# A router whose norm is applied behind its products, and expert sums and first turns moved between the units of an up-projection

## What was changed

In the router PE multiplies and transposes `xg`, x times the gain, as it becomes ready in pairs, half of it made by ACT and half by DVE behind the additions (`out_to_router`). The router's weights are now the stationary operand and the 256 tokens the moving one; the logits come out as 8x256 and are turned by two small transposes. The norm is summed in columns meanwhile (one number for each token on its partition, `rcol`), and is applied where the logits and the rows leave PSUM, as a scale for each partition; the rows leave in two halves. Both halves of the tokens are ranked at once. `places` is written in two halves; the gates and the overflow flag are formed in the course of the gather. The gather does the high parts of two steps and then their low parts. `iota` counts from 1, so that no subtraction is needed for the slots. One `take()` of DVE moves from the mixer's end to the gather's end.

In the experts the first turn stands after the second unit of up(1); quarters 2 and 3 of an expert's sums stand behind the first and the second unit of the up-projection after next (`n % GE == 2`); the last expert's last unit does bank 0 first, and its output is copied, subtracted and scattered in halves.

The diff, without the declarations of semaphores and what is said above; its parts are marked by engine:

```diff
# ScalarE
+                gain = norm_gain(3)
+                take()
...
+                    if j == 2:
+                        take()
+                    x_pair(3, j)
+                    square(j)
+                    act.activation(xg[:, 2 * j, :], xT[:, 2 * j, :], ACT.Copy, scale=gain(2 * j)).then_inc(gained_act, 1)
+
+            def router():
+
+                after(logits_done)
+                act.activation(rs[0:NE, :], PS[0:NE, 0, 0:S], ACT.Copy).then_inc(logits_out, 1)
+                after(summed)
+                act.activation(rcol[:, 0:NT], PS[:, 1, 0:NT], ACT.Sqrt, bias=epsc[:], scale=1.0 / D).then_inc(col_rooted, 1)
+                after(rows_done)
+                after(cols_ready)
+                token_rows(0)
+                ex = small[:, 32:48].rearrange("p (t e) -> p t e", t=NT)
+                after(logits_less)
+                act.activation(ex, ex, ACT.Exp).then_inc(logits_exped, 1)
+                token_rows(1)
+
+            def token_rows(t):
+                act.activation(rows_hi_T[:, t, :], banks(4 + 2 * t, 2), ACT.Copy, scale=rcol[:, t:t + 1]).then_inc(rows_hi, 1)
 
             def cum_exp():
...
+                        turn()
                     act.wait_ge(unit_used, used)
...
-                    if n % GE == GE - 1:
+                    if n == NG - 1:
+                        after(half_out)
+                        act.activation(ohi[:, 0:512], PS[:, 0, :], ACT.Copy).then_inc(out_hi, 1)
+                        act.wait_ge(unit_used, used)
+                        act.activation(ohi[:, 512:], PS[:, 1, :], ACT.Copy).then_inc(out_hi, 1)
...
-            root(SUMS)
-            C.next(h_scaled, 4)
-            after(logits_less)
-            ex = small[:, 32:48].rearrange("p (t e) -> p t e", t=NT)
-            act.activation(ex, ex, ACT.Exp).then_inc(logits_exped, 1)
-            after(rows_done)
-            act.activation(rows_hi_T[:].rearrange("p t d -> p (t d)"), banks(0, 4), ACT.Copy).then_inc(rows_hi, 1)
+            router()
...
# VectorE
+                gain = norm_gain(3)
+                take()
+                used = take()
+                for j in range(DK // 2):
+                    if j % 2:
+                        dve.wait_ge(unit_used, used + j // 2)
+                    else:
+                        after(bank_done)
+                    add_to_x(j)
+                    if j > 1:
+                        presum(j - 1)
+                    dve.wait_ge(x_added, 4 * 2 + j + 1)
+                    dve.tensor_scalar(xg[:, 2 * j + 1, :], xT[:, 2 * j + 1, :], gain(2 * j + 1), None,
+                                      ALU.mult).then_inc(gained_dve, 1)
+                presum(DK // 2 - 1)
+                presum_out()
...
+            def token_rows(t):
+                after(rows_hi)
+                dve.scalar_tensor_tensor(out=rows_lo_T[:, t, :], in0=banks(4 + 2 * t, 2), scalar=rcol[:, t:t + 1],
+                                         in1=rows_hi_T[:, t, :].bitcast(F32), op0=ALU.mult,
+                                         op1=ALU.subtract).then_inc(rows_ready, 1)
...
+                rb = vx[:, 72:80]
+                after(col_rooted)
+                dve.reciprocal(rcol[:, 0:NT], rcol[:, 0:NT]).then_inc(cols_ready, 1)
+                dve.wait_ge(cols_ready, DEPTH + 1)
+                after(logits_turned)
+                for t in range(NT):
+                    ins = dve.scalar_tensor_tensor(out=lg[:, t, :], in0=PS[:, 2, t * NE:(t + 1) * NE],
+                                                   scalar=rcol[:, t:t + 1], in1=rb, op0=ALU.mult, op1=ALU.add)
+                ins.then_inc(logits_taken, 1)
...
+                mine = lg.unsqueeze(3).to_broadcast([P, NT, NE, NE])
+                other = lg.unsqueeze(2).to_broadcast([P, NT, NE, NE])
+                earlier = vx[:, 80:144].rearrange("p (e j) -> p e j", e=NE).unsqueeze(1).to_broadcast([P, NT, NE, NE])
+                dve.tensor_tensor(gt, other, mine, ALU.is_gt)
+                step(dve.tensor_tensor(eq, other, mine, ALU.is_equal))
+                step(dve.tensor_tensor(eq, eq, earlier, ALU.mult))
+                step(dve.tensor_tensor(gt, gt, eq, ALU.add))
...
+                token_rows(0)
+                after(slots_done)
+                cnt = PS[:, 3, 0:NT * NE].rearrange("p (t e) -> p t e", t=NT)
+                dve.tensor_tensor(slots.rearrange("p (t e) -> p t e", t=NT), cnt, rank, ALU.mult).then_inc(slots_shifted, 1)
+                after(slots_shifted)
...
+            def gating():
+                dve.tensor_scalar(overflow[:], most, float(P), None, ALU.is_gt).then_inc(flag_ready, 1)
                 after(logits_exped)
                 step(dve.tensor_tensor(ex, ex, rank, ALU.mult))
                 step(dve.tensor_reduce(m, ex, AX, ALU.add))
                 step(dve.reciprocal(m, m))
                 dve.tensor_tensor(ex, ex, m.unsqueeze(2).to_broadcast([P, NT, NE]), ALU.mult).then_inc(gates_ready, 1)
...
+                def place(es):
+                    shape = [P, NT, NE // 2, P]
+                    slot_of = sl.rearrange("p (t e) -> p t e", t=NT)[:, :, es]
+                    dve.tensor_tensor(places[:, :, es, :], iota[:].unsqueeze(1).unsqueeze(1).to_broadcast(shape),
+                                      slot_of.unsqueeze(3).to_broadcast(shape), ALU.is_equal).then_inc(places_ready, 1)
+
+                place(slice(0, 4))
                 if r == 0:
+                    after(totals_done)
+                    dve.tensor_reduce(most, PS[0:1, 1, 32:32 + NE], AX, ALU.max).then_inc(slots_ready, 1)
...
+                    token_rows(1)
...
+                    if i == 4:
+                        place(slice(4, 8))
+                    if i == 6 and r == 0:
+                        gating()
                     after(gathered)
...
+                if r == 0:
+                    take()
...
+                    e = n // GE
+                    for i in range(4):
+                        if n == 1 and i == 2:
+                            turn()
+                        if n % GE == 2 and n > GE and 1 <= i <= 2:
+                            expert_to_x(e - 1, 1 + i)
+                        if n or i < 3:
+                            used = take()
...
+                    if n == 0:
+                        take()
...
-                turn()
...
-                    if n % GE == 1 and n > 1:
-                        expert_to_x(n // GE - 1, 2)
-                        expert_to_x(n // GE - 1, 3)
...
-            inverse()
-            normed(3, False)
             router()
             routed(0)
+            dve.wait_ge(flag_ready, 1)
...
# TensorE
-                claim(4)
-                pe.wait_ge(h_scaled, C.now(h_scaled))
+                claim(0)
+                claim(4, 4)
+                for j in range(DK // 2):
+                    after(gained_act)
+                    after(gained_dve)
+                    for k in (2 * j, 2 * j + 1):
+                        ins = mm(PS[0:NE, 0, 0:S], wr[:, k, :], xg[:, k, :], k == 0, k == DK - 1)
+                    if j == DK // 2 - 1:
+                        ins.then_inc(logits_done, 1)
+                    for k in (2 * j, 2 * j + 1):
+                        for t in range(NT):
+                            ins = pe.transpose(banks(4, 4)[:, t * D + k * P:t * D + (k + 1) * P],
+                                               xg[:, k, t * P:(t + 1) * P], ident[:])
+                ins.then_inc(rows_done, 1)
+                empty(0, 1, logits_out)
+                empty(4, 2, rows_ready)
+                empty(6, 2, rows_ready)
+                claim(1)
+                C.next(squared, 4)
+                after(presummed)
                 for t in range(NT):
-                    for k in range(DK):
-                        ins = mm(PS[:, 4, t * NE:(t + 1) * NE], hT[:, k, t * P:(t + 1) * P], wr[:, k, :],
-                                 k == 0, k == DK - 1)
-                ins.then_inc(logits_done, 1)
...
+                    ins = mm(PS[:, 1, t:t + 1], hT[:, 0, t * P:(t + 1) * P], ones[:, 0:1], t == 0, True)
+                ins.then_inc(summed, 1)
+                empty(1, 1, col_rooted)
+                claim(2)
+                pe.wait_ge(logits_out, C.now(logits_out))
                 for t in range(NT):
...
+                    ins = pe.transpose(PS[:, 2, t * NE:(t + 1) * NE], rs[0:NE, t * P:(t + 1) * P], ident[0:NE, 0:NE])
+                ins.then_inc(logits_turned, 1)
...
+                ins.then_inc(slots_done, 1)
...
+                    ins = mm(PS[0:1, 1, 32:32 + NE], ones[:, 0:1], rank[:, t, :], t == 0, t == NT - 1)
+                ins.then_inc(totals_done, 1)
+                empty(1, 1, slots_ready)
+                pe.wait_ge(rows_hi, NT)
...
-                after(places_ready)
...
+                for n in range(0, 16, 2):
+                    if n % DK == 0:
+                        after(places_ready)
                     for j, src in enumerate((rows_hi_T, rows_lo_T)):
```

(86 more changed lines are left out.)

97 lines of the change are left out of this document (40 added, 57 removed).

## The computation

```python
h = rms_norm(x, norm_ffn[l])              # x * rsqrt(mean(x*x) + EPS) * gain
x = x + moe_swiglu(h, moe_router_w[j], moe_router_b[j], moe_w_gate[j], moe_w_up[j], moe_w_down[j])

def moe_swiglu(h, w_router, b_router, w_gate, w_up, w_down):
    t = h.reshape(B * S, D)
    logits = (t @ w_router) + b_router
    top_v, top_i = lax.top_k(logits, TOP_K)
    top_w = jax.nn.softmax(top_v, axis=-1)
    gates = sum(one_hot(top_i, N_EXPERTS) * top_w)
    for e in range(N_EXPERTS):             # swiglu: silu(t @ gate) * (t @ up) @ down, inner width 3584
        out = out + gates[:, e:e + 1] * swiglu(t, w_gate[e], w_up[e], w_down[e])
```

## The kernel as it stood

| | us |
|---|---|
| median of three runs (lowest, highest) | 2675.93 (2669.7, 2685.15) |
| the profiled execution's own time | 2669.63 |
| its span, first to last instruction | 2667.8 |
| PE busy | 2534.3 |
| DVE busy | 1919.3 |
| ACT busy | 1489.4 |

### Profiler output for the unedited kernel

The page is one execution under the profiler, slowest core; times in us unless marked ns, Lnnn a source line. Parts: engine busy times, 40 slices in busy tenths (PEclk is TensorE's granted clock), DMA queues, the critical chain, the costliest instruction groups (busy, mean ns, idle before and its releaser), DMA issues.

```text
span 2667.8 us, 38535 instructions
## 1 busy us (share of the span) xinstructions
PE 2534.3 (95%) x16700; PEld 2259.1 (85%) x16700; DVE 1919.3 (72%) x1702; ACT 1489.4 (56%) x1460; POOL 0.2 (0%) x4
## 2 busy tenths in 40 slices
PE   7989999988999999999999999899999999999998
PEld 6879999777787878787787877888999998899998
DVE  6666556665788888888888888746776575667655
ACT  5354345443676777676677767446544354465433
POOL 0000000000000000000000000000000000000000
PEclk9999999898999999999999999999999999999999
DMA  6225544221799989999998999432435443243452
GB/s 235 94 79 196 184 178 155 106 75 57 274 362 350 364 345 359 352 352 355 352 360 343 352 355 364 179 123 99 142 129 203 177 164 134 97 142 143 174 189 81
DMA packets 83451, 585.31 MB, mean 219 GB/s; under 512 B 9416, under 2 KB 11176, under 8 KB 12752
## 3 DMA queue, kind: packets, MB, share of 16 engines
q1 hardware_dynamic: 83280, 582.81, 58.8%
HBM read 581.72 MB, written 1.05 MB: 218 GB/s over the span
## 4 chain that ended last, share of the span: by engine, by line
PE 79%; DVE 12%; ACT 6%; issue 2%; DMA 1%; DVEq 0%; ACTq 0%
PE PS L1620 77%; DVE wlo L962 4%; ACT whi L526 3%; DMA raw<-in_wm 1%; PE PS L2096 1%; ACT pb L629 1%; ACT pt L643 1%; DVE hT L1011 1%; PE PS L1825 1%; DVE rstd L1003 1%; DVE pb L1130 0%; DVE stat L1118 0%; DVE pb L1112 0%; ACT hhi L553 0%; DVE hlo L978 0%
## 5 line engine op out<-in xcount | busy, mean ns | idle before, releaser
L962 DVE TENSOR_TENSOR wlo<-raw,whi 128x2048 fp32r<-128x2048 f32 x550 | 1258.1, 2290 | 409.1 <-ACT whi L526 399.4
L526 ACT ACTIVATE whi<-raw 128x2048 fp32r<-128x2048 f32 x550 | 1051.3, 1913 | 310.5 <-PE PS L1620 283.5
L1620 PE MATMUL PS<-hhi,whi 128*128 128x256 f32 x1984 | 573.4, 289 | 10.4 <-DVE wlo L962 3.8
L1620 PE MATMUL PS<-hlo,whi 128*128 128x256 f32 x1984 | 565.7, 285 | 0.0
L1620 PE MATMUL PS<-hhi,wlo 128*128 128x256 f32 x1984 | 565.5, 285 | 0.0
L1620 PEld LDWEIGHTS PS<-hhi,whi 128*128 128x128 f32 x1984 | 385.1, 194 | 25.4 <-issue 13.3
L1620 PEld LDWEIGHTS PS<-hlo,whi 128*128 128x128 f32 x1984 | 385.2, 194 | 0.2
L1620 PEld LDWEIGHTS PS<-hhi,wlo 128*128 128x128 f32 x1984 | 384.8, 194 | 0.0
L1620 PE MATMUL PS<-whi,xghi 128*128 128x512 f32 x896 | 360.5, 402 | 2.3 <-ACT pm L770 2.1
L1620 PE MATMUL PS<-wlo,xghi 128*128 128x512 f32 x896 | 355.7, 397 | 0.0
L1620 PE MATMUL PS<-whi,xglo 128*128 128x512 f32 x896 | 355.5, 397 | 0.0
(11 more groups left out here) (351 smaller groups left out, 3643.2 us busy)
## 6 DMA issues: line engine op xcount, KB each, us to landing
raw<-in_wm SPq DMA_DIRECT2D x336, 1024.0 KB, 5.5
raw<-in_ws SPq DMA_DIRECT2D x214, 1024.0 KB, 4.8
xT<-in_xT SPq DMA_DIRECT2D x4, 256.0 KB, 6.7
bsum<-in_bsum SPq DMA_DIRECT2D x1, 1024.0 KB
out_T<-hT SPq DMA_DIRECT2D x4, 256.0 KB, 2.5
lmask<-in_lmask SPq DMA_DIRECT2D x1, 512.0 KB
lbw<-in_lbw SPq DMA_DIRECT2D x1, 256.0 KB
tri<-in_tri SPq DMA_DIRECT2D x1, 256.0 KB
```

The lines of the kernel that those rows point to most:

```text
L526: act.activation(whi[s % SPLIT][:], raw[s % RAW][:], ACT.Copy).then_inc(hi_ready, 1)
L962: dve.tensor_tensor(wlo[s % SPLIT][:], raw[s % RAW][:], whi[s % SPLIT][:].bitcast(F32), ALU.subtract).then_inc(lo_ready, 1)
L1620: return pe.matmul(out, a, b, start=start, stop=stop, skip_group_check=True)
```

## A guess before measuring

TensorE, busy 95% of the span, bounds the kernel; only its waits and lower-clock time can be won. 14.0 + 2.4 + 9.5 + 0.5 = 26.4 us off the median 2675.93 gives 2649.5, range 2638 to 2664.

## Timing with the edit

Change in run time: -0.95%.

The changed kernel takes 2651.61 us (median of four runs, 2649.66 to 2653.26) against 2675.52 for the kernel before (four runs, 2669.7 to 2685.15): a ratio of 0.9905 with a 95% interval of 0.9881 to 0.993. Faster was forecast, at 2649.5; the time is 2.1 us above that and inside the range. Its profiled execution took 2652.36 us, with a span of 2650.6.

A forecast was written before the change was run, and what follows sets the result against it.

The forecast's parts named there:

- The router: From the mixer's last unit to the gather: the gather begins at 634.3 in place of 648.31, 14.0 us won.
- the counts: Prefix counts in the router, between the ranking and the last small step before `places`: 1.66 us, as in the old kernel.
- The first turn: Start of the experts: with the turn two units later, PE's 2.62 us wait for `mact` mostly goes; 2.4 us won.
- The boundaries: Turns between experts: PE's seven waits for DVE's additions to `xT` go, 9.5 us won; 4.8 if half return.
- The tail: Last expert's output, copied and subtracted in halves: the subtraction's first half ends sooner, 0.5 us won, between 0 and 1.
- Rival A: Expert boundaries: the wait comes back at the third sum or behind a weight split; 2659.0 us, chance 0.12.
- Rival B: Router: the lower clock takes hold of the new products and transposes, 5.1 us lost; 2654.6 us, chance 0.12.
- Rival C: Experts: weight loads become the pace, at 343 GB/s the stage takes 1027 us; slower, 2688.3 us, chance 0.05.
- Rival D: Router: no gain, since the gather waits for something late anyway (ACT's second copy or the sums); 2663.5 us, chance 0.05.

The follow-up runs named there:

- after_again: The changed kernel run again unchanged, for a second profile: 2647.85 us (five runs) against 2677.67 for the kernel before, ratio 0.9888.
- router_only: The changed router and gather with the old order of the experts: 2662.56 us against 2678.76 for the kernel before, ratio 0.9947.
- experts_only: The old router and gather with the new order of the experts: 2663.36 us, ratio 0.9955 to the kernel before.
- old_form_logits: The changed kernel with xg stationary again in the router: 32 passes of eight columns, no small transposes of the logits; a single time of 2653.84 us.
- filled_waits: The changed kernel with unread products put into PE's waits for the ranking, `places` and `pm`: 2643.99 us (four runs), ratio 0.9871 to the kernel before.

## Review

### Why the prediction was right, and where its sizes were off

**The router (14.0, measured 14.3).** The steps were right in kind, and each was near. By the starts of the rows above: sixteen passes of logits and sixteen transposes 638.52 - 632.43 = 6.09 (forecast 6.02); the sums 0.55 to the root (0.50); root and reciprocal 0.49 to the first step behind them (0.45); the ranking to the counts 642.06 - 639.56 = 2.50 (2.44); the last small steps and half of `places` 644.68 - 643.15 = 1.53 (1.49). The term that was mis-sized is the counts: I took the old 1.66, and it was 643.15 - 642.06 = 1.09. Two things were in the old number that are not in the new: its first 0.45, up to 641.36, in which PE still had the old transposes to finish, and the lower level, at which the six passes took 1.21 where they took 0.81 here. The counts gave 0.57, the others lost 0.26: 12.25 to the gather, against 12.56. The forecast let the gather begin at the lower level, and it does (0.50 from 643). ACT's table load, 1.28, was hidden as supposed (640.75 to 642.03).

**The first turn (2.4, measured 1.9).** The wait for the low part of the next unit came as forecast, 0.30 for the 0.2:

```profile
685.75 0.50 PE L1704 MATMUL PS<-whi,xghi 128*128 128x512 f32 x1 [0.30 <-DVE wlo L997]
```

What I did not count is the clock at the experts' start: behind the wait for `pm`, 2.1 us as before, the first units run at the lower level for 4.4 us where it was 3.6, which costs half of the 0.8. 2.62 - 0.30 - 0.4 = 1.9. That part belongs to the execution: in `after_again` only 3.4 us of the stretch were at the lower level, and it took 134.71, 2.35 less than before, nearly the 2.4 of the forecast.

**The boundaries (9.5, measured 11.8).** The mechanism was right and the size too small. The list of waits gave 9.5 for seven: five of 1.23, one of 1.41 and one of 1.91. The undisturbed distances between output copies fell by 1.47 each (124.45 to 122.98), 10.3 for seven, where seven undisturbed waits are listed with 8.6, as the repeat of the kernel before has them. A listed wait begins only at the modelled end of the product ahead, 0.28 behind its start, though products of its kind follow one another in 0.12; and the four transposes behind a wait are 0.06 longer. So the list says too little. The other 1.5 belong to the execution and not to the change. In the first profile of before two distances are 124.80 and 124.98, 0.9 more than the rest together, and its last boundary waited 0.7 longer than the rest. Late loads stand ahead of them: ACT waited for one, the splits behind it came late, and with them DVE's addition in the same queue:

```profile
1196.44 1.92 ACT L526 ACTIVATE whi<-raw 128x2048 fp32r<-128x2048 f32 x1 [1.61 <-DMA raw<-in_wm]
...
1204.06 0.66 PE L2096 MATMUL PS<-ident,mact 128*128 128x128 f32 x4 [1.41 <-DVE xT L1399]
```

In the repeat the distances are even, and there it is the slow last but one unit that costs 1.5. So that the sum of 9.5 came near 10.3 is in part luck: it had late loads in it.

**The tail (0.5, measured 1.4).** The wait for `olo` fell by 0.53 (2.72 to 2.19), as worked out. I left out two things behind it: the first two quarters of the scattered sums ran at the upper level, 0.12 for a pass in place of 0.21, behind the shorter wait, and the next block's first wait, for `ulo`, fell from 2.78 to 2.19. The latter seems to belong to the experts' half of the change (2.7 in `router_only`, 2.3 in `experts_only`), but it does not repeat closely: `after_again` has 2.57, and a tail of 8.10. Which step causes it is not shown.

**Rival A** needed a wait for `xT` at the third sum or late splits behind DVE's addition: there is no wait at a turn, and all distances are equal to 0.02 in the first profile (to 0.13 in the second). **Rival B** did not happen, but `old_form_logits` shows that its mechanism exists. **Rival C** is refuted for this pace: the experts' 352.3 MB in 986.8 us are 357 GB/s, PE lost 0.3 to weights, and ACT waited 15.3 us in 14 places for loads (690 to 1620 us), where it had waited 26.1 in 29. That difference is none of the change's: the repeats have 9.2 in 10 places (before) and 9.0 in 10 (changed). Little is held in reserve, though: experts that ran 2 us ahead met late loads in `filled_waits`. The moved bytes of the 40 slices of the changed kernel:

```profile
GB/s 236 96 80 176 190 182 153 96 96 48 297 361 354 367 353 362 361 356 358 358 358 358 364 354 350 159 128 105 149 129 191 191 160 128 107 132 144 175 191 80
```

The experts' slices lie at 350 to 367 GB/s. The Trainium skill's bound of 358 GB/s (DMA: Bandwidth & Descriptors, Where 436 GB/s comes from) is not passed by the mean, but it is by the highest slice, 367 over 66 us; so it does not hold strictly for this kernel on one core. **Rival D** is refuted by the 14.3.

**Why the sum fits less well than the time.** The stretch won 29.6, and the first medians differ by 23.9 only, the second pair's by 29.8. The two profiled executions show how that can be: their spans differ by 17.2, which is the 29.6 less 10.7 by which M came later (632.43 against 621.74) and less 1.7 behind N (986.7 against 985.0 us; between 984.4 and 987.2 in the eleven profiles, and not followed further). The runs without a profile don't show their M, so that it moved the medians too is likely and not shown. That the forecast of 2649.5 came within 2.1 us is thus in part luck: with 29.6 taken from the median of before it would have been 2646.3, and the nine runs of the changed kernel (2641.53 to 2653.64) lie on both sides of it.

### What to carry to other kernels

A wait that a list of idle times shows is better sized by a period of the loop in two traces than by its listed sum, which said 1.23 for an undisturbed wait where the period gave 1.47. When a stage is shortened, look at the granted clock of the stage behind it: here 0.8 us more at the lower level took back part of one gain, and a start that was 1.3 us later cost only 0.5 to 0.8. And where runs of one kernel spread by 10 us, find the stretch that spreads and compare the stretch that was changed by itself.

### What was not expected of the hardware

- The level can fall while PE is busy without a gap: at about 637.1 us of `old_form_logits`, under eight-column products and transposes. Under 256-column products with the same transposes between them it stayed at 1.00, in seven profiles.
- Before the router, where the eleven programs are alike, an execution spends between 48 and 72 us at the lower level, and the time to the router goes with it (620.8 to 633.8 us); the same kernel had 48 and 65 in its two profiles before the change.
- In the changed kernel PE was granted 1.00 through 640 to 642, where it had no product, and was at 0.50 only from shortly before 643, behind the first of the counts; the gather's products paid for it until nearly 650. And the same wait of 1.8 us, for `malo` in the last expert, left the level at 1.00 in most profiles and at 0.50 in three, a difference of 1.5 us.
